# Cross-attention to memory: probabilities times memory tokens first, value weight second

**Trace summary.** One profiled execution on the slowest core, in us unless ns is written; L12 is line 12 of the kernel. 1 busy time (PEld: TensorE's weight loads), 2 busy tenths in 40 slices (PEclk: granted clock), 3 DMA queues, 4 the chain that ended last, 5 costly groups with the idle time before them and its releaser, 6 DMA issues.

```text
span 334.7 us, 5002 instructions; the slowest of 8 cores (330.5 to 334.7 us)
## 1 busy us (share of the span) xinstructions
PE 317.5 (95%) x1775; PEld 242.1 (72%) x1775; DVE 238.4 (71%) x452; ACT 208.4 (62%) x369; POOL 31.4 (9%) x69
## 2 busy tenths in 40 slices
PE   8699979999999999999999999999999999999880
PEld 6378369899888689999995776995456556765630
DVE  2535758664678756567669978866498899959884
ACT  3665365646663445445549593665799999867742
POOL 3005910010010202302100000000000000000000
PEclk9799997999999999999999999999999999999997
DMA  6999772441643382149696999999999999999911
GB/s 132 306 302 342 232 251 65 127 127 23 228 127 125 92 284 71 61 122 301 204 275 226 279 329 320 309 302 244 286 340 312 339 337 330 304 325 326 337 48 31
DMA packets 21653, 76.31 MB, mean 228 GB/s; under 512 B 2427, under 2 KB 2555, under 8 KB 21629
## 3 DMA queue, kind: packets, MB, share of 16 engines
q1 hardware_dynamic: 21549, 75.73, 71.8%
q0 software_dynamic: 80, 0.26, 0.4%
HBM read 75.72 MB, written 0.26 MB: 227 GB/s over the span
## 4 chain that ended last, share of the span: by engine, by line
PE 71%; DMA 14%; ACT 6%; DVE 5%; issue 2%; SPq 1%; ACTq 0%; DVEq 0%
PE bank L1504 18%; PE bank L1505 17%; PE bank L1506 17%; DMA more<-stream 12%; PE bank L1537 6%; ACT w_h L526 3%; DMA raw<-stream 3%; PE bank L1548 2%; DVE w_l L532 2%; PE bank L1803 2%; PE bank L1804 1%; PE bank L1611 1%; PE bank L1612 1%; PE bank L1872 1%; ACT g_c L1026 1%
## 5 line engine op out<-in xcount | busy, mean ns | idle before, releaser
L532 DVE TENSOR_TENSOR w_l<-raw,w_h 128x1024 fp32r<-128x1024 f32 x55 | 66.1, 1221 | 16.3 <-ACT w_h L526 15.8
L526 ACT ACTIVATE w_h<-raw 128x1024 fp32r<-128x1024 f32 x55 | 56.3, 1050 | 4.8 <-DMA raw<-stream 2.8
L532 DVE TENSOR_TENSOR w_l<-more,w_h 128x1024 fp32r<-128x1024 f32 x40 | 47.8, 1220 | 11.8 <-ACT w_h L526 11.8
L526 ACT ACTIVATE w_h<-more 128x1024 fp32r<-128x1024 f32 x40 | 41.1, 1053 | 5.7 <-DMA more<-stream 4.9
L1504 PE MATMUL bank<-w_h,x_l 128*128 128x256 f32 x128 | 37.8, 295 | 2.1 <-DVE w_l L532 2.1
L1505 PE MATMUL bank<-w_l,x_h 128*128 128x256 f32 x128 | 36.8, 288 | 0.0
L1506 PE MATMUL bank<-w_h,x_h 128*128 128x256 f32 x128 | 36.7, 287 | 0.0
L1504 PE MATMUL bank<-w_h,a_l 128*66 128x512 f32 x72 | 33.3, 463 | 0.2 <-DVE a_l L1316 0.2
L1505 PE MATMUL bank<-w_l,a_h 128*66 128x512 f32 x72 | 28.3, 393 | 0.0
L1506 PE MATMUL bank<-w_h,a_h 128*66 128x512 f32 x72 | 28.3, 393 | 0.0
L1504 PEld LDWEIGHTS bank<-w_h,x_l 128*128 128x128 f32 x128 | 25.0, 196 | 3.3 <-DVE w_l L532 2.3
(11 more groups left out here) (233 smaller groups left out, 714.4 us busy)
## 6 DMA issues: line engine op xcount, KB each, us to landing
raw<-stream SPq DMA_DIRECT2D x77, 512.0 KB, 8.6
more<-stream SPq DMA_DIRECT2D x50, 512.0 KB, 10.3
more_m<-stream SPq DMA_DIRECT2D x12, 512.0 KB, 12.8
raw<-stream SPq DMA_DIRECT2D x6, 256.0 KB, 6.9
cst<-consts SPq DMA_DIRECT2D x1, 364.5 KB, 10.2
h<-own SPq DMA_DIRECT2D x1, 264.0 KB
xot<-own_t SPq DMA_DIRECT2D x1, 264.0 KB, 9.8
k_s<-g_final POOLq DMA_DIRECT2D x1, 256.0 KB, 5.7
```

Of the source, the lines that this page charges most:

```text
L526: nc.scalar.activation(cut_slot(c)[0], entry(r), ACT.Copy).then_inc(rounded, 1)
L532: nc.vector.tensor_tensor(o_l, entry(r), o_h.bitcast(F32), ALU.subtract).then_inc(split, 1)
```

**Old kernel.**

| what | before |
| --- | --- |
| median of 3 runs | 335.51 us (335.13 to 335.8) |
| the profiled execution, its own time | 336.44 us |
| its span, slowest core (others from 330.5) | 334.7 us |
| PE / DVE / ACT busy | 317.5 / 238.4 / 208.4 us |
| read by DMA | 75.72 MB, in stream entries of 512 KB |
| chain that ended last, by engine | PE 71%, DMA 14%, ACT 6%, DVE 5% |

**Reference program.**

```python
def memory_cross_attention(a, mem_n, w_q, w_kv, w_o):     # mem_n = rmsnorm(mem, g_mem)
    q = (a @ w_q).reshape(B, S, 4, 256)
    k, v = jnp.split(mem_n @ w_kv, 2, axis=-1)             # each reshaped to (B, 256, 4, 256)
    s = jnp.einsum('bshd,bmhd->bhsm', q, k) * 256 ** -0.5
    p = jax.nn.softmax(s, axis=-1)
    o = jnp.einsum('bhsm,bmhd->bshd', p, v).reshape(B, S, D_MODEL)
    return o @ w_o
```

**Patch.** The values of the memory are no longer formed. Before, `MV` units computed memory tokens times value weight, then each head's probabilities were multiplied with its values. Now the probabilities of all 4 heads (4 x 66 columns) are multiplied with the memory tokens (`memory_sums`, 8 blocks of 128 features), the result is scaled by the gain and cut, and then multiplied with each head's value weight (`memory_values`). The norm of a memory token moves into the cut of the probabilities. The memory tokens by row come as two more stream entries (`mem`). Two `MK` units move from before `WO` to behind it and behind `WQ`; the value weights' eight chunks stand behind `WQ` in the stream. The core of the diff:

```diff
-MEMV0 = MEMK0 + KT
-WO0 = MEMV0 + 2
-MEMV1 = WO0 + 8
-WQ0 = MEMV1 + 2
-MEMV2 = WQ0 + 8
-XO0 = MEMV2 + 4
+MK_EARLY = 6
+WO0 = MEMK0 + MK_EARLY
+MEMK6 = WO0 + 8
+WQ0 = MEMK6 + 1
+MEMK7 = WQ0 + 8
+MEMV0 = MEMK7 + 1
+XO0 = MEMV0 + 8
...
+    ahead = {W_IN + 2: ("ms", 0), W_IN + 3: ("ms", 1), W_IN + 4: ("mT", 0), W_IN + 5: ("mT", 1),
+             WO0 - 1: ("mem", 0), WO0: ("mem", 1)}
...
-MORE_K0 = RPOS[("w", MEMK0 + 8)]
-MORE_V0 = RPOS[("w", WO0 + 8)]
+MORE_K0 = RPOS[("w", WO0)]
+MORE_V0 = RPOS[("w", MEMK6 + 2)]
...
-UNITS += [("MV", c, i) for c in range(4) for i in range(MT)]
...
-    for m in range(KT):
+    for m in range(MK_EARLY):
         unit(("MK", m))
...
-    for i in range(MT):
-        unit(("MV", 0, i))
-        cut_chunk(WO0 + (5, 6)[i])
+    for c in (1, 3, 4):
+        cut_chunk(WO0 + c)
+    ew.append(("YN",))
+    for c in (5, 6):
+        cut_chunk(WO0 + c)
...
+                elif kind == "mem":
+                    r = RPOS[s]
+                    entry_landed(act, r)
+                    act.wait_ge(used, MEMK0)
+                    nc.scalar.activation(mt_h[:, s[1], :], entry(r), ACT.Copy).then_inc(rounded, 1)
...
+            def ot_round(k):
+
+                act.wait_ge(ot_done, k + 1)
+                nc.scalar.activation(ot_h[:, k, :], PJ[k % 3][:, 0:NX * TOK], ACT.Copy, scale=col(V_MEM + k))\
+                  .then_inc(ot_hi, 1)
...
-            unit(("MV", 1, 0))
+            pe.wait_ge(rms[S_Y], 2 * RMS_DONE)
             turn_h(0, h1_add, 3, YB, a1_turned)
-            unit(("MV", 1, 1))
+            unit(("MK", 6))
             turn_h(1, h1_add, 4, SC[0], a1_turned)
...
+            def memory_sums(k):
...
+                pe.wait_ge(xp_lo, 2)
+                pe.wait_ge(split, SPLITS[RPOS[("mem", 1)]])
+                d = slice(k * P, (k + 1) * P)
+                o = PJ[k % 3][:, 0:NX * TOK]
+                for t in range(MT):
+                    ph, pl = (xp[:, :, :].rearrange("p (j t) c -> p t j c", t=MT)[:, t, :, :] for xp in (xp_h, xp_l))
+                    last = mm3(o, mt_h[:, t, d], mt_l[:, t, d], ph, pl, t == 0, t == MT - 1)
+                last.then_inc(ot_done, 1)
+
+            def memory_values(j):
+
+                o = (PT[0], SC[0])[j // 2][0:TOK, (j % 2) * XD:(j % 2 + 1) * XD]
+                f = slice(j * TOK, (j + 1) * TOK)
+                for k in range(KT):
+                    c = MEMV0 + 2 * j + k // 4
...
+                    pe.wait_ge(ot_lo, k + 1)
+                    wh, wl = w_view(c, "V")
+                    last = mm3(o, ot_h[:, k, f], ot_l[:, k, f], wh[:, k % 4, :], wl[:, k % 4, :], k == 0, k == KT - 1)
...
             xscores(0)
-            unit(("MV", 2, 0))
+            unit(("MK", 7))
             turn_q(1)
             pe.wait_ge(qx_lo, 1)
             turn_xp(0)
-            unit(("MV", 2, 1))
+            pe.wait_ge(pj_free, len(UNITS))
             xscores(1)
-            pe.wait_ge(qx_ready, 2)
-            xvalues(0)
-            unit(("MV", 3, 0))
             pe.wait_ge(qx_lo, 2)
             turn_xp(1)
+            for k in range(KT):
+                memory_sums(k)
+            pe.wait_ge(qx_ready, 2)
+            memory_values(0)
+            memory_values(1)
+            memory_values(2)
             pe.wait_ge(xp_lo, 1)
             turn_ox(0)
-            unit(("MV", 3, 1))
-            pe.wait_ge(pj_free, len(UNITS) - 1)
-            wom(0)
-            pe.wait_ge(pj_free, len(UNITS))
-            xvalues(1)
-            wom(1)
-            pe.wait_ge(xp_lo, 2)
-            turn_ox(1)
-            for i in range(2, 7):
+            memory_values(3)
+            for i in range(4):
+                if i == 2:
+                    pe.wait_ge(xp_lo, 2)
+                    turn_ox(1)
+                wom(i)
+            for i in range(4, 7):
                 wom(i)
```

More of the change, by code:

```diff
@@ L85, with memk_chunk, chunk_places @@
          {DN0 + DN_ORDER.index(e) for e in DN_MID + DN_END}
-def memv_chunk(c):
-    return (MEMV0, MEMV1, MEMV2, MEMV2 + 2)[c]
+def memk_chunk(m):
+    return MEMK0 + m if m < MK_EARLY else (MEMK6, MEMK7)[m - MK_EARLY]
+def chunk_places():
+    at = 2 * W_IN
+    places = {}
+    for first, n in [(memk_chunk(m), 1) for m in range(KT)] + \
+            [(MEMV0, 2), (WO0, 8), (MEMV0 + 2, 2), (WQ0, 8), (MEMV0 + 4, 4)]:
+        for i in range(n):
+            places[first + i] = at
+            at += 1
+    return [places.get(c, c) for c in range(NW)]
+PLACE = chunk_places()
 def ring_order():
@@ L96, in ring_order @@
             [("w", 1), ("xs", 0), ("xs", 1), ("w", 2), ("xs", 2), ("xs", 3), ("w", 3), ("w", 4), ("w", k3)]
+    ahead = {W_IN + 2: ("ms", 0), W_IN + 3: ("ms", 1), W_IN + 4: ("mT", 0), W_IN + 5: ("mT", 1),
+             WO0 - 1: ("mem", 0), WO0: ("mem", 1)}
     for c in [c for c in range(5, NW) if c != k3]:
-        order += {W_IN + 2: [("ms", 0)], W_IN + 3: [("ms", 1)], W_IN + 4: [("mT", 0)], W_IN + 5: [("mT", 1)]}.get(c, [])
+        if c in ahead:
+            order.append(ahead[c])
         order.append(("w", c))
     return order
-RING = ring_order()
+ENTRIES = ring_order()
+RING = [(kind.replace("mem", "ms"), PLACE[i] if kind == "w" else i) for kind, i in ENTRIES]
 NRING = len(RING)
-RPOS = {e: r for r, e in enumerate(RING)}
-CUT = [e[0] in ("xT", "mT") or e[0] == "w" and e[1] not in DIRECT for e in RING]
+RPOS = {e: r for r, e in enumerate(ENTRIES)}
+CUT = [e[0] in ("xT", "mT", "mem") or e[0] == "w" and e[1] not in DIRECT for e in ENTRIES]
 HALVED = (("xT", 0), ("w", 0), ("xT", 1))
@@ L113, in pieces @@
     return 2 if e[0] == "xT" or e == ("w", 0) else 1
-SPLITS = [sum(cut * pieces(e) for e, cut in zip(RING[:r + 1], CUT)) for r in range(NRING)]
+SPLITS = [sum(cut * pieces(e) for e, cut in zip(ENTRIES[:r + 1], CUT)) for r in range(NRING)]
 SPLITS[0] = SPLITS[1]
@@ L120 @@
 W0_PIECE = [2, 4]
-SQUARED = [sum(e[0] in ("xs", "ms") for e in RING[:r + 1]) for r in range(NRING)]
+SQUARED = [sum(e[0] in ("xs", "ms") for e in ENTRIES[:r + 1]) for r in range(NRING)]
 RAW = 6
@@ L170 @@
 UNITS += [("MK", m) for m in range(KT)]
-UNITS += [("MV", c, i) for c in range(4) for i in range(MT)]
 UPOS = {u: n for n, u in enumerate(UNITS)}
-HI_UNITS = [sum(u[0] in ("K", "QT", "V", "MK", "MV") for u in UNITS[:n + 1]) for n in range(len(UNITS))]
+HI_UNITS = [sum(u[0] in ("K", "QT", "V", "MK") for u in UNITS[:n + 1]) for n in range(len(UNITS))]
 K_UNITS = [sum(u[0] in ("K", "MK") for u in UNITS[:n + 1]) for n in range(len(UNITS))]
@@ L189, in last_chunk @@
     if u[0] == "MK":
-        return MEMK0 + u[1]
-    if u[0] == "MV" and u[2] == MT - 1:
-        return memv_chunk(u[1]) + 1
+        return memk_chunk(u[1])
     return None
@@ L211, in cut_chunk @@
         for r in range(seen + 1, RPOS[("w", c)] + 1):
[L212 to L215, removed]
+            if ENTRIES[r][0] != "w":
+                ew.append(ENTRIES[r])
+            elif ENTRIES[r][1] not in DIRECT:
+                ew.append(("W", ENTRIES[r][1]))
         seen = max(seen, RPOS[("w", c)])
@@ L406, in hymba_layer @@
             km_h, km_l = sbt("km_h", [P, KT, MEM], F32R), sbt("km_l", [P, KT, MEM], F32R)
[L407 removed]
+            mt_h, mt_l = sbt("mt_h", [P, MT, D], F32R), sbt("mt_l", [P, MT, D], F32R)
         g_tok, u_tok = sb("g_tok", [P, 2, 512]), sb("u_tok", [P, 2, 512])
@@ L423, in hymba_layer @@
             m_h, m_l = sbt("m_h", [P, KT, MEM], F32R), sbt("m_l", [P, KT, MEM], F32R)
+        with in_turn() as sbt:
+            ot_h, ot_l = sbt("ot_h", [P, KT, NX * TOK], F32R), sbt("ot_l", [P, KT, NX * TOK], F32R)
         more_m = sb("more_m", [P, MORE_M, CH])
+        sb("past_ot", [P, 128])
         qx = pr[:, :, :].rearrange("p a b -> p (a b)")
@@ L433, in hymba_layer, with xp_t @@
         a2_f = y_f
+        def xp_t(xp, hp, t):
+            return xp[:, 4 * hp:4 * hp + 4, :].rearrange("p (j t) c -> p t j c", t=MT)[:, t, :, :]
         V_MIX, V_MEM, V_Y, V_CROSS, V_FFN, V_CW, V_CB, V_B, V_WF = 0, 8, 16, 24, 32, 40, 106, 128, 129
@@ L469, in hymba_layer @@
             "xs_done", "xmin_ready", "xp_exp", "xp_turned", "xp_hi", "xp_lo"))
-        xv_done, xinv, ox_ready, ox_turned, ox_hi, ox_lo = (sem(n) for n in (
-            "xv_done", "xinv", "ox_ready", "ox_turned", "ox_hi", "ox_lo"))
+        ot_done, ot_hi, ot_lo = sem("ot_done"), sem("ot_hi"), sem("ot_lo")
+        xinv, ox_ready, ox_turned, ox_hi, ox_lo = (sem(n) for n in (
+            "xinv", "ox_ready", "ox_turned", "ox_hi", "ox_lo"))
         h2_add, sq2, a2_turned, a2_full, a2_hi, a2_lo, a2_packed = (sem(n) for n in (
@@ L588, in _ @@
                 if BEFORE[r] is not None:
-                    if RING[BEFORE[r]][0] in ("xs", "ms"):
+                    if ENTRIES[BEFORE[r]][0] in ("xs", "ms"):
                         sp.wait_ge(squared, SQUARED[BEFORE[r]])
@@ L593, in _ @@
                     else:
-                        sp.wait_ge(used, RING[BEFORE[r]][1] + 1)
+                        sp.wait_ge(used, ENTRIES[BEFORE[r]][1] + 1)
                 if r == MORE_K0:
@@ L599, in _ @@
```

(146 more changed lines are left out.)

18 lines of the change are left out of this document (removed).

**Outcome.** New time over old: 1.0228, so slower.

The kernel after takes 343.16 us (342.52 to 343.79, 4 runs) against 335.65 us of the kernel before on the same chip: a ratio of 1.0228, 95% interval 1.0203 to 1.0252. The change makes the kernel 7.5 us slower. (Runs in which one half of the chip was clocked down are left out of all ratios and times, so that for one experiment only two runs count.)

What follows compares the result with a forecast made beforehand. The prediction took the weight stream to bound the kernel: about 6 us of idle DMA time filled, against 3.1 us for two added entries, net about 3 us less, giving 332.5 us, between 328 and 337.5.

Steps and rivals of the forecast that it cites:

- TensorE work falls by 8.6 us: Memory attention: 216 matmuls for formed values, 25.9 us, become 144 for sums and values, 17.3 us, so 8.6 us less.
- The output projection starts up to five units (14 us) sooner: Ahead of the output projection: units move behind it, so it starts up to five units (14 us) sooner.
- Only the stream limits what TensorE can gain: Whole kernel: the weight stream ends last, so faster TensorE helps only by earlier transfers; the full 8.6 us can't come out.
- Chunks will be eaten faster, so about 6 us of idle DMA time will be filled: 160 to 180 us: faster-eaten projection chunks fill nearly all 5.7 us of DMA idle time and smaller gaps, about 6 us.
- Two more stream entries cost 3.1 us: Weight stream: memory tokens by row add 2 x 512 KB at 338 GB/s, 3.1 us against the gain.
- The way to a slower kernel: one serial chain, cuts late, slots full, 338.5 us: Memory attention: waits hold ScalarE's and VectorE's queues, no idle time is won, entries paid in full; about 338.5 us, slower 0.27.

**Why the prediction was wrong.**

**The main cause.** The change takes away most of the units (products that need only the stream and the inputs) that TensorE worked on while the softmax of the memory attention passed through ScalarE and VectorE, and makes that attention one chain: scores, softmax, sums over memory tokens, cuts, values. VectorE was busy for 7.6 to 10 of each 10 us from 180 to 220 us in the kernel before already, and its fixed order puts weight cuts of 1.2 us (the step that makes the low part of a weight chunk) ahead of the chain's small steps, so TensorE now waits for cuts that have nothing to do with the chain. Shown by runs: with VectorE's weight cuts halved from the output projection's seventh chunk to the end of the memory's own output projection, the kernel after went from 1.023 to 1.009 of the kernel before (1.0067 to 1.0119), while the same halving left the kernel before at 0.999 (0.9968 to 1.0009). With the sums freed from waiting for the probabilities, and the cuts left whole, two runs stood at 1.007 and 1.013. With both it was at 1.000 (0.9976 to 1.0026): these two together are the loss, and each alone gives back about half. Freeing the sums also takes away idle time ahead of them, and with it much of the half clock, which is told below.

How the waits reach the end: a buffer of the weight stream takes a new entry when its chunk has been cut, and while TensorE waited, cuts stood still as well (VectorE made one weight cut between 210.3 and 224.0 us). So the DMA engines idled more, 13.9 to 17.6 us from 150 to 250 us on the eight cores where it had been 8.5 to 11.8 us, and the last stream entry on the chain landed at 325.7 us in place of 319.7 us. This path is read from the traces; no run changed it alone.

Point by point:

- *TensorE work falls by 8.6 us.* Right at full clock: the profile counts 1703 matmuls for 1775, the 72 fewer that were forecast. At full clock the 264-column matmuls of the sums follow each other after 0.125 us and those of the values after 0.12 us: 48 x 0.125 + 96 x 0.12 = 17.5 us, forecast 17.3 us. But the sums run on a critical chain: they took 8.05 us (214.26 to 222.31) in place of 6.0 us, because the idle time ahead of them had dropped the clock.
- *The output projection starts up to five units (14 us) sooner.* On the slowest core it started 10.8 us sooner, and the medians of the eight cores lie 12.9 us apart. Four units (11.5 us) went from ahead of it, so the count was off by one. But two of the four had only moved behind it, and were paid there. On the slowest core 3.6 us of the lead were gone when the queries began, and the rest at the MLP's start.
- *Only the stream limits what TensorE can gain.* Half right: the stream still ends the chain in both kernels. But the forecast looked for the next limit behind TensorE among the DMA engines alone. In the window from 180 to 190 us of the kernel before VectorE was busy for all of 10 us, and TensorE's gaplessness there was made by filler units. The next limit in these stages was VectorE's queue, and the chain that runs through it.
- *Chunks will be eaten faster, so about 6 us of idle DMA time will be filled.* This is the step that failed, and it failed because VectorE had been left out. The reverse happened: the DMA engines were idle for 7.2 us instead of 3.7 us between 160 and 170 us, and for 5.9 us instead of 0.9 us between 220 and 230 us, as the slots of most chunks come free only when they are cut, and cuts stood behind steps of the chain.
- *Two more stream entries cost 3.1 us.* No run shows this as a loss: without them the kernel stood at 1.021 (1.0175 to 1.0237), and the DMA engines were idle for 17.2 to 22.9 us from 150 to 250 us, longer than with them.
- *The way to a slower kernel: one serial chain, cuts late, slots full, 338.5 us.* This is what happened, with too low a price and too low a chance (0.27). It counted the unfilled idle time at its old size and the two entries, 3 us over the kernel before, and left out that TensorE's waits themselves make the idle time of the DMA engines longer and delay the MLP: measured 7.5 us.

The half clock is a smaller part. In the kernel after the sums' matmuls were 0.22 us apart after the idle time and 0.125 us later, which are TensorE's 1.2 and 2.4 GHz. With matmuls whose result nobody reads put into the waits, the sums ran at 0.125 us from the second on, and the kernel was at 1.019 (1.0151 to 1.0221), some 1.4 us better, with overlapping intervals. The Trainium skill, page "TensorE: Matmul & The Clock Gate", Part 1, has these two levels and says that activity releases the throttle; this trace agrees, with 0.22 us between the first 20 or so matmuls of the sums and 0.125 us between the later ones.

The Trainium skill, page "Perfetto Trace Analysis", section "Optimization Strategy", says that where the most-contended engine changes over a kernel, interleaving the regimes may help. The kernel before did this with the units that formed the values, and the trace agrees: from the scores to the MLP TensorE stood idle for 0.2 us there, and for 6.4 us once they were pulled apart.

What stays open: order and amount of VectorE's work aren't fully told apart. Putting the small steps ahead of the cuts in the memory attention alone gave 1.0175 (1.0142 to 1.0209), less than halving the cuts, which also eased the projection stage. Nor is it shown why the kernel with freed sums and halved cuts, whose MLP starts some 2 us earlier than in the kernel before with halved cuts, doesn't end earlier. Its DMA engines were idle for 7.6 to 11.0 us from 150 to 250 us, against 7.9 to 15.8 us there, so its stream had little more time for the two added entries (3.1 us by the forecast's sum). That would do it, but the pair wasn't tried without the entries. And no run put real filler work back into the waits.

**What to carry to other kernels.**

Before taking work from the busiest engine, ask whether that work is on the chain or fills its waits: an engine without a gap may be gapless only because fillers stand there. Take the next limit from the window of the stage (here VectorE at 10.00 of 10 us), not from the kernel's end. And when a stage turns into a chain, look through each in-order queue that it passes for bulk work that stands ahead of its small steps: halving such work, in both kernels and with a wrong output, is quick to try and shows whether it counts.

**What was not expected of the hardware.**

A wait of TensorE can cost more than its length. After waits of 2.63, 2.30 and 1.42 us within some 10 us the granted clock of the window was 0.56, and the first 20 or so matmuls of the sums ran at half speed, 0.22 us apart instead of 0.125 us, about 1.9 us in all. All eight cores show a lower mean clock than before, 0.965 to 0.980 against 0.983 to 0.994. But not every wait does this: the same wait of 2.92 us ahead of the projection's second chunk left the granted clock of the window from 170 to 180 us at 0.83 in the kernel after, and at 1.00 in the one whose later waits were filled with matmuls.
